# Reordering the taps, the squares and GpSimd's products in the group loop of a hybrid mLSTM/GLA block

## The diff under test

In groups 2 to 6 GpSimd waits for the taps of both halves before it multiplies gk; xt_lo stands behind that product. VectorE does the first half's taps ahead of gt_lo and ktw there. ScalarE starts the second half of the convolution ahead of the squares of the next group's rows, and makes the guess of their scale ahead of the SiLU; VectorE's variance moves ahead, between the two GLA updates.

```diff
@@ GpSimd
                 read_out(pool, f"gk{g}")
-
+                if g > 1:
+                    pool.wait_ge(conv_done, 2 * g + 2)
                 tt(gk[:], gk[:], ekw[:], ALU.mult).then_inc(gkw_ready, 1)
                 if g:
                     xt_low(g + 1)
@@ ScalarE
                 if g:
+                    conv_start(f"K23{g}", 1, kc, HEADS)
                     rows_squares(g + 1)
-                    conv_start(f"K23{g}", 1, kc, HEADS)
                     xt_high(g + 1)
+                    guess(("group", g + 1))
                 silus()
                 act.wait_ge(norm_ss, TILES * (g + 2))
                 conv_silu(g, kc, k_ready)
                 logs_and_exps()
-                if g:
-                    guess(("group", g + 1))
@@ VectorE
-            def row_scale(which, into):
+            def variance(which):
 
                 dve.wait_ge(norm_ss, TILES * (NORM[which] + 1))
                 ts(var[:], ss[:], 1.0 / D, EPS, ALU.mult, ALU.add).then_inc(norm_var, 1)
+
+            def row_scale(which, into):
+
+                if which[0] != "group" or which[1] < 2:
+                    variance(which)
                 dve.wait_ge(norm_guess, NORM[which] + 1)
@@ VectorE, the group loop
-                weigh_keys(g - 1)
+                if g == 1:
+                    weigh_keys(g - 1)
                 conv_taps(g, 0, kc, HEADS)
+                if g > 1:
+                    weigh_keys(g - 1)
                 gla_key(f"gk{g}", 1, g)
@@
                 conv_taps(g, 1, kc, HEADS)
                 add_gla(0, g - 1)
+                variance(("group", g + 1))
                 add_gla(1, g - 1)
```

## What the kernel has to compute

```python
u = rmsnorm(x, mix_norm_g) @ w_in            # split into mq, mk, mv, mo, mi, mf, gq, gk, gv, gr, ga
qk = silu(causal_conv(concat([mq, mk]), conv_w, conv_b))     # 4 taps along the sequence
mq, mk = split(qk)
# mLSTM state, chunk by chunk:
C_new = decay * C + einsum('bhsd,bhse->bhde', wk, vc);  n_new = decay * n + sum(wk)     # wk = weight * key
# GLA state, chunk by chunk:
kw = kc * exp(bL - b)                        # b: running sum of the log decay
S_new = exp(bL) * S + einsum('bhsd,bhse->bhde', kw, vc)
...
x = x + concat([h_m, h_g]) @ w_out           # then cross-attention, squared-ReLU MLP, final norm
```

## The kernel as it stood

| | before |
|---|---|
| median of three runs | 787.69 us |
| the profiled execution, its own time | 787.76 us |
| span of the slowest core in it | 785.9 us |
| TensorE busy | 739.2 us, 94% |
| VectorE busy | 559.4 us, 71% |
| ScalarE busy | 423.2 us, 54% |
| GpSimd busy | 121.1 us, 15% |

### Profiler output for the unedited kernel

One profiled execution on the slowest core, in us unless ns is written; L12 is line 12 of the kernel. 1 busy time (PEld: TensorE's weight loads), 2 busy tenths in 40 slices (PEclk: granted clock), 3 DMA queues, 4 the chain that ended last, 5 costly groups with the idle time before them and its releaser, 6 DMA issues.

```text
span 785.9 us, 12428 instructions; the slowest of 8 cores (775.0 to 785.9 us)
## 1 busy us (share of the span) xinstructions
PE 739.2 (94%) x4946; PEld 673.3 (86%) x4946; DVE 559.4 (71%) x943; ACT 423.2 (54%) x758; POOL 121.1 (15%) x166
## 2 busy tenths in 40 slices
PE   1779799999999999999999999999999999999996
PEld 1779599898979797989988889899888999999985
DVE  2478977878788787897547778776757766665664
ACT  3565635354453545455646466565755765555552
POOL 5003504022231313080180001010000000000000
PEclk9979899999999999999997999999999999999999
DMA  9841210602121110425333533647446566666651
GB/s 130 211 101 46 63 55 10 99 2 68 42 55 55 55 55 1 161 57 159 108 108 109 161 108 109 194 140 223 141 145 176 170 190 189 190 201 190 188 159 54
DMA packets 53657, 91.87 MB, mean 117 GB/s; under 512 B 7424, under 2 KB 16736, under 8 KB 53472
## 3 DMA queue, kind: packets, MB, share of 16 engines
q1 hardware_dynamic: 53168, 89.51, 40.0%
q0 software_dynamic: 288, 1.57, 0.6%
q10 hardware_dynamic: 144, 0.00, 0.0%
HBM read 90.02 MB, written 1.05 MB: 116 GB/s over the span
## 4 chain that ended last, share of the span: by engine, by line
PE 57%; DVE 1%; ACT 0%; issue 0%; DVEq 0%
PE pair L1588 17%; PE pair L1589 17%; PE pair L1590 17%; PE pair L1871 1%; PE pair L1795 1%; PE pair L1810 1%; PE pair L1885 0%; PE pair L1946 0%; PE pair L1889 0%; PE pair L1858 0%; PE pair L1927 0%; PE pair L1926 0%; ACT rows L597 0%; PE pair L1903 0%; PE pair L1669 0%; PE pair L1941 0%
## 5 line engine op out<-in xcount | busy, mean ns | idle before, releaser
L1275 DVE SCALAR_TENSOR_TENSOR w_lo<-raw,gains,w_hi 128x512 fp32r<-128x512 f32 x176 | 131.1, 777 | 51.5 <-ACT w_hi L597 51.3
L597 ACT ACTIVATE w_hi<-raw,gains 128x512 fp32r<-128x512 f32 x176 | 121.3, 719 | 65.0 <-PE pair L1590 61.6
L1588 PE MATMUL pair<-xt_hi,w_hi 128*128 128x256 f32 (+1 forms) x384 | 108.1, 281 | 0.1
L1589 PE MATMUL pair<-xt_lo,w_hi 128*128 128x256 f32 (+1 forms) x384 | 107.9, 281 | 0.0
L1590 PE MATMUL pair<-xt_hi,w_lo 128*128 128x256 f32 (+1 forms) x384 | 107.7, 281 | 0.0
L1588 PE MATMUL pair<-xt_hi,wk_hi 128*128 128x260 f32 x256 | 77.5, 303 | 21.6 <-DVE wk_lo L1035 21.3
L1110 DVE SCALAR_TENSOR_TENSOR kc<-u,conv_w,kc 128x256 f32<-128x256 f32 x96 | 78.1, 849 | 17.7 <-ACT kc L597 16.5
L1273 DVE TENSOR_TENSOR w_lo<-raw,w_hi 128x512 fp32r<-128x512 f32 x80 | 55.0, 692 | 48.8 <-ACT w_hi L597 48.8
L597 ACT ACTIVATE w_hi<-raw 128x512 fp32r<-128x512 f32 x80 | 50.3, 631 | 55.0 <-PE pair L1590 54.5
L1590 PE MATMUL pair<-xt_hi,wk_lo 128*128 128x260 f32 x256 | 74.9, 293 | 0.0
L1589 PE MATMUL pair<-xt_lo,wk_hi 128*128 128x260 f32 x256 | 74.8, 292 | 0.0
(11 more groups left out here) (331 smaller groups left out, 1886.5 us busy)
## 6 DMA issues: line engine op xcount, KB each, us to landing
raw<-in_w SPq DMA_DIRECT2D x64, 512.0 KB, 4.8
raw<-in_w_in SPq DMA_DIRECT2D x28, 512.0 KB, 4.7
raw<-in_xt SPq DMA_DIRECT2D x28, 260.0 KB, 3.6
tok<-in_xrows SPq DMA_DIRECT2D x4, 1024.0 KB, 4.9
xr<-in_xrows SPq DMA_DIRECT2D x4, 1024.0 KB, 4.9
raw<-in_wk_x SPq DMA_DIRECT2D x8, 512.0 KB, 4.4
raw<-in_w_out SPq DMA_DIRECT2D x8, 512.0 KB, 4.9
raw<-in_wq_x SPq DMA_DIRECT2D x8, 512.0 KB, 3.8
```

The source lines that it names most:

```text
L597: return nc.scalar.activation(to, src, func, **kw)
L1275: ins = stt(out=w_lo[:, n % RING, :], in0=src, scalar=gains[:, gain, kt:kt + 1], in1=hi, op0=ALU.mult, op1=ALU.subtract)
L1588: mm(dst, left_hi, right_hi, start=start, stop=False, skip_group_check=True)
L1589: mm(dst, left_hi, right_lo, start=False, stop=False, skip_group_check=True)
```

## Timing with the edit

Faster: a run takes 1.3% less time than it did.

The changed kernel takes 777.55 us (median of four runs, 775.88 to 779.17) against 788.09 us before, measured alongside: 10.5 us less. The ratio is 0.9866, with a 95% interval of 0.9843 to 0.9888.

What follows compares the result with a forecast made beforehand. The prediction took TensorE to bound the group loop; removing five waits of 1.55 us, 7.8 us, and perhaps part of the first pass's 1.8 us, gave 779.4 us, between 777.0 and 783.5; faster 0.88.

Steps and rivals of the forecast that it cites:

- Which wait ends: Before the third head product: TensorE's five waits of up to 1.6 us on VectorE's px update, 7.8 us, should go.
- The six taps of the second half without GpSimd beside them: VectorE, second half: with GpSimd held, six taps of 486 ns should take about 3.0 us instead of 5.87.
- Their start: Second half's taps: about two of the 3.04 us wait for ScalarE should go, starting at about 172.6 instead of 174.67.
- How much earlier than needed the second GLA update ends: Update to end near 178.3; TensorE could use its PSUM pair from 181.4, so some 3 us to spare.
- gt_lo, which moves behind the first half's taps: Its end moves from 201.7 to about 205.5; the product needing its PSUM pair starts at 206.76, margin about 1.3 us.
- The way to a slower time: gt_lo lands at 209; second key product waits 2.2 us in five groups; 11 us lost, about 791 us; slower 0.05.
- The sum: Over the group loop: five waits of 1.55 us, 7.8 us, and perhaps part of the first pass's 1.8 us.
- TensorE's wait of 1.8 us for the first pass's copy of px: In the first pass: of TensorE's 1.8 us waiting for this copy, perhaps a part would go.

## Review

### Why the prediction was right, and one term too small

The main cause: before the change TensorE stood once in each of the groups 2 to 6 before the third head product (H2, one of the four products of the mLSTM state), because VectorE's second GLA update emptied that product's PSUM pair too late. The change ends the update 3.9 us before TensorE wants the pair, and a group takes 40.54 us instead of 42.40; five groups give 9.3 of the 10.5 us measured (788.09 to 777.55). On each of the eight cores the stretch from the first pass's copy of nst, the small n state, to its last update is that much shorter, 240.9 us instead of 250.1 to 250.2; the other 1.2 us are within what the cores differ by ahead of that stretch, and are not explained. The cause was shown from both sides. With only VectorE's two updates moved ahead of the slow taps, and nothing of the change, this wait was gone and the kernel became 6.3 us faster by the ratio; the stretch took about 244.0 us on seven of the eight cores, for TensorE then waited for a later update in a new place. With 6.2 us of work added on VectorE in each group of the changed kernel, so that the update came too late again, the wait came back as five times 1.4 us, the stretch took 249.4 to 249.5 us and the time went to 787.85 us; with 3.1 us of added work no wait came back, and the stretch took 240.8 to 241.0 us.

- Which wait ends, and that it ends wholly: right. TensorE's five waits on px are gone on every core, and between 140 and 220 us it is busy for all of the time on the traced core.
- The six taps of the second half without GpSimd beside them: 3.0 us were predicted, 2.81 measured. Their start, after 0.67 us of waiting instead of 3.04, is a little better than predicted too.
- How much earlier than needed the second GLA update ends: 3 us predicted, 3.9 measured (the update ends at 166.30, the product begins at 170.16). That xt_lo now falls on the px updates does no harm: they take 1.27 us as before.
- gt_lo, which moves behind the first half's taps: a margin of 1.3 us was predicted ahead of the product that needs its pair. It ends at 191.53 + 0.75 = 192.28 and the product begins at 193.80, so 1.5 us, and no wait arises. The way to a slower time, in which gt_lo lands too late and TensorE waits for it in five groups, did not come about.
- The sum: five waits of 1.55 us were put at 7.8 us. This term was too small. They cost 1.86 us each, 9.3 us. The idle time in the trace starts at the end of the last matmul's record (0.39 us long), while matmuls in a stream begin 0.23 us apart, and the first one after a wait is slower: its record is 0.50 us long, and the next one begins 0.34 us behind it. In the kernel with the wait put back, a listed wait of 1.41 us made the group 1.71 us longer.
- TensorE's wait of 1.8 us for the first pass's copy of px, of which part was to go: not settled. After the change it is 1.4 us on the traced core, and between cores it varies from 0.3 to 3.0, before from 0.4 to 3.3.

The prediction gave two reasons for the earlier update: GpSimd held until the taps are done, and ScalarE's convolution ahead of its squares. Each one alone suffices: with the hold alone the kernel took 778.48 us, with the convolution ahead of the squares alone 777.92, with all parts 777.55, and the stretch between the updates of nst took 240.8 to 241.0 us in all three. The first half's taps ahead of gt_lo and ktw alone gave 783.80, for they leave 0.71 us of the wait. The scale guess and the variance, which also moved, were not tried by themselves; without them the whole gain is there.

### What to carry to other kernels

Find the one wait that the bounding engine has in a loop, and ask by how much its releaser is late and how much it would gain by being earlier; beyond that, no improvement counts. Several parts of a change that each clear the same wait are worth that wait once, so try each alone before adding up their gains. Read the worth of a wait from the length of the loop, not from the idle time alone: here it was 0.3 us more for each wait, and that length agreed within 0.1 us on cores whose times differed by 8 us and more.

### What the runs showed of the hardware

VectorE's taps read two operands from SBUF. They took 0.47 us each alone (2.81 for six). Of the six that took 5.87 us the first ones still ran alone, for GpSimd's xt_lo began 1.06 us after them; single ones of the six took from 0.48 to 1.53 us. GpSimd pays as well: its four xt_lo took 5.98 us beside the taps and 5.13 us beside the px updates. The px updates, which read one operand from PSUM, took 1.27 us beside xt_lo and without it. The Trainium skill, page "SBUF — State Buffer", section "Who interferes with whom", says that a VectorE instruction with two SBUF inputs contends with a GpSimd instruction that reads SBUF. The trace agrees: 5.87 us against 2.81.

I had not expected how much the smallest instructions suffer. After the change GpSimd's xt_lo runs where VectorE computes the row scale, and the product of y and var, 128x2 elements and 164 ns at the median, took 1.17 us there: about the time of one instruction of GpSimd's (5.13 / 4 = 1.28). It ended at 169.03 + 1.17 = 170.20, and GpSimd's last xt_lo at 165.05 + 5.13 = 170.18, so it looks as if it stood until that instruction was done; no run tried this by itself. So the slowing moved to instructions of next to no size. TensorE does not wait for them here: VectorE soon waits for TensorE instead, 0.98 us before its third head update.
